# A block kernel whose fp32 weights are cast in SBUF over its first tiles, instead of in DRAM by casting DMAs

**Profiler page.** The page is one execution under the profiler, slowest core; times in us unless marked ns, Lnnn a source line. Parts: engine busy times, 40 slices in busy tenths (PEclk is TensorE's granted clock), DMA queues, the critical chain, the costliest instruction groups (busy, mean ns, idle before and its releaser), DMA issues.

```text
span 1827.1 us, 29799 instructions; the slowest of 8 cores (1809.3 to 1827.1 us)
## 1 busy us (share of the span) xinstructions
PE 1499.3 (82%) x9440; PEld 715.6 (39%) x9440; DVE 646.6 (35%) x1032; ACT 662.9 (36%) x1160; POOL 393.0 (22%) x613
## 2 busy tenths in 40 slices
PE   0434003998999989998999899989999899989996
PEld 0111001453445434543454344544454345434442
DVE  1201000543434344434353334434343434342533
ACT  1201001543255334533454335432553245333531
POOL 0201000322132223222132203221322232220412
PEclk9867556999999999999999999999999999989998
DMA  6989999564965578565956396548655775549451
GB/s 112 149 150 146 123 110 179 191 219 122 220 206 186 162 202 237 168 190 159 263 156 202 114 237 215 204 138 232 191 190 157 209 230 173 184 149 269 128 179 52
DMA packets 172550, 324.57 MB, mean 178 GB/s; under 512 B 19568, under 2 KB 60656, under 8 KB 171632
## 3 DMA queue, kind: packets, MB, share of 16 engines
q1 hardware_dynamic: 171072, 297.37, 55.5%
q0 software_dynamic: 1328, 25.30, 12.1%
HBM read 322.20 MB, written 50.86 MB: 204 GB/s over the span
## 4 chain that ended last, share of the span: by engine, by line
PE 65%; issue 6%; SPq 6%; DVE 6%; DMA 6%; another core or an unknown queue 4%; POOL 4%; ACT 3%; DVEq 0%; POOLq 0%; ACTq 0%
PE ps_pb L212 33%; PE ps_pb L263 11%; PE ps_pb L360 6%; PE ps_pb L283 6%; PE ps_pb L379 4%; SPq L990 3%; DMA sb_wn<-w_b 2%; SPq L1014 2%; DMA sb_xa<-x 2%; DVE sb_big L764 2%; ACT sb_HP L502 2%; SPq L1006 1%; PE ps_pb L297 1%; POOL sb_sso L900 1%
## 5 line engine op out<-in xcount | busy, mean ns | idle before, releaser
L212 PE MATMUL ps_pb<-sb_hT,sb_wn 128*128 128x512 bf16 x3072 | 706.2, 386 | 85.4 <-DMA sb_wn<-w_b 46.0
L212 PEld LDWEIGHTS ps_pb<-sb_hT,sb_wn 128*128 128x128 bf16 x3072 | 301.3, 99 | 453.7 <-issue 120.2
L283 PE MATMUL ps_pb<-sb_big,sb_wn 128*32 128x512 bf16 x2048 | 128.9, 394 | 132.9 <-DMA sb_wn<-w_b 122.0
L263 PE MATMUL ps_pb<-sb_wn,sb_hT 128*128 128x512 bf16 x1024 | 227.5, 383 | 9.0 <-DVE sb_u L670 8.1
L263 PEld LDWEIGHTS ps_pb<-sb_wn,sb_hT 128*128 128x128 bf16 x1024 | 100.9, 99 | 133.0 <-issue 14.5
L283 PEld LDWEIGHTS ps_pb<-sb_big,sb_wn 128*32 128x32 bf16 x2048 | 61.5, 99 | 193.2 <-issue 150.9
L955 POOL TENSOR_TENSOR sb_U<-sb_U,sb_FP 128x512 f32<-128x512 f32 x32 | 42.6, 1361 | 386.1 <-DVE sb_FP L720 386.1
L906 POOL TENSOR_TENSOR sb_yb<-sb_FP 128x512 bf16<-128x512 f32 x64 | 81.0, 1266 | 207.6 <-DVE sb_FP L784 207.6
L360 PE MATMUL ps_pb<-sb_big,sb_wn 128*128 128x512 bf16 x512 | 121.1, 379 | 5.5 <-DVE sb_big L764 5.5
L716 DVE CAST sb_HP<-sb_U 128x512 bf16<-128x512 f32 x64 | 27.4, 428 | 269.0 <-ACT sb_U L557 269.0
L212 PE MATMUL ps_pb<-sb_big,sb_wn 128*128 128x512 bf16 x512 | 119.6, 379 | 0.0
(11 more groups left out here) (94 smaller groups left out, 1614.0 us busy)
## 6 DMA issues: line engine op xcount, KB each, us to landing
sb_wn<-w_b SPq DMA_DIRECT2D x768, 256.0 KB, 4.3
sb_big<-usc SPq DMA_DIRECT2D x256, 135.0 KB, 5.2
w_b<-w POOLq DMA_DIRECT2D x22, 1024.0 KB, 48.9
sb_xa<-x SPq DMA_DIRECT2D x32, 512.0 KB, 4.7
sb_U<-x SPq DMA_DIRECT2D x32, 512.0 KB, 5.6
out<-sb_U SPq DMA_DIRECT2D x32, 512.0 KB, 6.8
usc<-sb_u SPq DMA_DIRECT2D x64, 136.0 KB, 6.8
w_b<-w POOLq DMA_DIRECT2D x4, 512.0 KB, 19.6
```

Source lines behind the costliest of these rows:

```text
L212: i = e.matmul(pb[b][:], lhsT=wap[:, kc * 128:(kc + 1) * 128], rhs=src[:, kc, :], start=(kc == 0), stop=(kc == 7))
L263: i = e.matmul(pb[b][:], lhsT=hT[:, t % 2, kc, s * 128:(s + 1) * 128], rhs=wap[:, (kc % 2) * 512:(kc % 2) * 512 + 512], start=(kc == 0), s ...
L283: i = e.matmul(pb[b][32 * g:32 * g + 32, :], lhsT=wap[:, g * 256 + j * 32:g * 256 + j * 32 + 32], rhs=u4[:, c, g, 4 * j:4 * j + 512], star ...
```

**Timings so far.**

- median of 3 runs: 1827.37 us (1824.19 to 1829.91)
- the profiled execution: 1828.7 us, span 1827.1 us
- spans of the 8 cores: 1809.3 to 1827.1 us
- PE busy: 1499.3 us (82%)
- VectorE, ScalarE, GpSimd busy: 35%, 36%, 22%
- DMA packets: 324.57 MB, mean 178 GB/s

**Reference program.**

```python
h = rms_norm(x, norm_g)
proj = h @ w_in
(c_val, c_gate, c_z, q, k, v, g_lr, g_r, m_conv, m_gla) = jnp.split(proj, IN_SPLITS, axis=-1)
# conformer_conv_branch: u = c_val * sigmoid(c_gate); causal depthwise convolution of width 31
# over positions, + conv_b; silu(layer_norm(u)) * silu(c_z); @ w_conv_out
y_conv = conformer_conv_branch(c_val, c_gate, c_z, conv_w, conv_b, conv_ln_g, conv_ln_b, w_conv_out)
z = g_lr @ gate_w2 + gate_b
log_a = jax.nn.log_sigmoid(z) / 16.0
o = gla_chunked(q, k, v, log_a)      # S_t = diag(a_t) S_{t-1} + k_t^T v_t, o_t = q_t S_t
y_gla = (rms_norm(o, gla_norm_g) * silu(g_r)) @ w_gla_out
y = sigmoid(m_conv) * y_conv + sigmoid(m_gla) * y_gla
out = rms_norm(x + y @ w_out, final_g)
```

**Patch.** The casting DMAs are gone. Weights come into five fp32 stages of SBUF (`wf`), from which VectorE (two of three) and ScalarE (one of three) cast them into the ring of bf16 slots, which has 11 slots in the first three tiles; from the fourth tile on the stages serve as ten more slots. The cast units are stored from SBUF to `w_b`, spread over the first three tiles: `stored_in` says in which tile a unit is stored, and in that tile and those before it is loaded as fp32. So 88 units come as fp32 in the first tile, 44 in the second and 16 in the third; 52, 28 and 16 units are stored in them. The eight convolution units are multiplied out on VectorE from a table of taps and stored once. Some start-up work moves: `x` is loaded first (two of its four first tiles go into another buffer), memsets and small casts go to GpSimd, and the first tile's gate projections come after its fourth weight unit. ScalarE has the same `casts` as VectorE, for the engine "A".

```diff
-CASTS = [(a, 2) for a in range(0, 8, 2)] + [(a, 4) for a in range(8, N_U, 4)]
+NB = 11
+NS = 5
+LEAD = 6
+TE = 3
+EARLY = TE * N_U
+RING = [NB + i for i in range(2 * NS)] + [(EARLY + i) % NB for i in range(NB)]
...
+def is_conv(u):
+    return 24 <= u < 32
+def stored_in(u):
+    if u < 16:
+        return 1 + u % 2
+    if u < 24:
+        return 2
+    if u < 64:
+        return 0
+    if u < 88:
+        return u % 2
+    return 1
...
+class Weights:
...
+    def __init__(self, n_tiles):
...
+        self.fresh = [g < EARLY and not is_conv(g % N_U) and stored_in(g % N_U) >= g // N_U for g in range(n)]
+        self.built = [g < N_U and is_conv(g) for g in range(n)]
+        self.slot = [g % NB if g < EARLY else RING[(g - EARLY) % len(RING)] for g in range(n)]
+        self.keep = [g < EARLY and stored_in(g % N_U) == g // N_U for g in range(n)]
...
+        for g in range(n):
+            sl = self.slot[g]
+            self.prev[g] = last.get(sl)
+            self.stores_before[g] = stored.get(sl, 0)
+            last[sl] = g
+            if self.fresh[g]:
+                k = len(staged)
+                self.stage[g], self.stage_use[g] = k % NS, k // NS + 1
+                self.engine[g] = "A" if k % 3 == 2 else "D"
+                casts[self.engine[g]] += 1
+                self.cast[g] = casts[self.engine[g]]
+                staged.append(g)
+            elif not self.built[g]:
+                landed[sl] = landed.get(sl, 0) + 1
+                self.land[g] = landed[sl]
+            if self.keep[g]:
+                stored[sl] = stored.get(sl, 0) + 1
+                self.store_no[g] = stored[sl]
+        self.staged = staged
+        self.stored_at = {g % N_U: g for g in range(n) if self.keep[g]}
...
-        wn = sb("wn", [128, NR, 1024], BF16)
+        wn = sb("wn", [128, NB, 1024], BF16)
+        wf = sb("wf", [128, NS, 1024], F32)
+        wfb = wf[:].rearrange("p s t -> p (s t)").bitcast(BF16).rearrange("p (s t) -> p s t", s=2 * NS)
...
+        def cast_done(g):
+            return (a_wc if W.engine[g] == "A" else d_wc), W.cast[g]
...
             def weights(t, uid):
                 g = t * N_U + uid
-                q.wait_ge(s_wn[g % NR], 16 * (g // NR + 1))
-                return wn[:, g % NR, :]
+                if W.fresh[g]:
+                    q.wait_ge(*cast_done(g))
+                elif W.built[g]:
+                    q.wait_ge(d_bc, uid - U_CONV(0) + 1)
+                else:
+                    q.wait_ge(s_wn[W.slot[g]], 16 * W.land[g])
+                return slot(g)
...
             for s in range(4):
                 x_transposes(0, s)
-            banks([0, 1, 2, 3, 4, 5, 7])
-            gate_in(0)
-            gate_z(0)
             for t in range(n_tiles):
                 more = t + 1 < n_tiles
                 banks([0, 1, 2, 3, 4, 5, 7])
                 for c in range(8):
                     glu(t, c)
+                    if t == 0 and c == 1:
+                        gate_in(0)
+                        gate_z(0)
                 values(t, 0)
...
+            turn_cast = {"next": 0}
+            def casts(t, uid):
+                while turn_cast["next"] < len(W.staged) and W.staged[turn_cast["next"]] <= t * N_U + uid + LEAD:
+                    g = W.staged[turn_cast["next"]]
+                    turn_cast["next"] += 1
+                    if W.engine[g] != "D":
+                        continue
+                    if W.prev[g] is not None:
+                        q.wait_ge(*unit_done(W.prev[g] // N_U, W.prev[g] % N_U))
+                    if W.stores_before[g]:
+                        q.wait_ge(s_ws[W.slot[g]], 16 * W.stores_before[g])
+                    q.wait_ge(s_wf[W.stage[g]], 16 * W.stage_use[g])
+                    e.tensor_copy(out=slot(g), in_=wf[:, W.stage[g], :]).then_inc(d_wc, 1)
+            def conv_weights(c):
+                q.wait_ge(c_cst, 16)
+                g = U_CONV(c)
+                q.wait_ge(*unit_done(0, W.prev[g]))
+                if W.stores_before[g]:
+                    q.wait_ge(s_ws[W.slot[g]], 16 * W.stores_before[g])
+                e.tensor_tensor(out=slot(g).rearrange("p (k m) -> p k m", k=32),
+                                in0=taps[:, c, :].unsqueeze(2).to_broadcast([128, 32, 32]),
+                                in1=delta.unsqueeze(1).to_broadcast([128, 32, 32]), op=ALU.mult).then_inc(d_bc, 1)
...
                         b = next_bank()
+                        casts(t, U_V(half) + s)
+                        if t == 0:
+                            conv_weights(4 * half + s)
                         if half == 0 or s % 2 == 0:
...
                 x_norm(0, s)
-            banks([0, 1, 2, 3, 4, 5, 7])
-            for _ in range(5):
-                next_bank()
+                casts(0, 2 * s - LEAD)
             for t in range(n_tiles):
                 more = t + 1 < n_tiles
                 banks([0, 1, 2, 3, 4, 5, 7])
                 for c in range(8):
+                    casts(t, U_CG(c))
                     glu(t, c)
-                    if c < 4:
+                    if t == 0 and c == 1:
+                        for _ in range(5):
+                            next_bank()
+                    if t == 0:
+                        if c >= 4:
+                            decay_scan(t, c - 4)
+                    elif c < 4:
                         decay_scan(t, c)
                     else:
                         decay_sub(t, c - 4)
+                if t == 0:
+                    for h in range(4):
+                        decay_sub(t, h)
                 chunk_decays(t)
                 values(t)
                 for c in range(8):
...
             q = Queue(e)
-            issued = [0]
-            def casts(upto):
-                while issued[0] < len(CASTS) and CASTS[issued[0]][0] < upto:
-                    a, n = CASTS[issued[0]]
-                    e.dma_start(out=w_b[a:a + n], in_=w_f[a:a + n]).then_inc(s_cast[issued[0]], 16)
-                    issued[0] += 1
+            def constants():
+                e.memset(scanm[:], 1.0).then_inc(g_cst, 1)
+                q.wait_ge(g_cst, 1)
+                e.memset(scanm[:].rearrange("p (c t) -> p c t", c=4)[:, :, 0:1], 0.0).then_inc(g_cst, 1)
+                e.memset(u[:], 0.0).then_inc(g_cst, 1)
+                e.memset(onesb[:], 1.0).then_inc(g_cst, 1)
+            def small_weights():
+                q.wait_ge(c_cst, 16)
+                e.tensor_copy(out=wglr[:], in_=cst[:, 256:512]).then_inc(g_cst, 1)
+                e.tensor_copy(out=gw2[:], in_=cst[:, 512:1024]).then_inc(g_cst, 1)
+                e.tensor_copy(out=maskb[:], in_=cst[:, 128:256]).then_inc(g_cst, 1)
...
-            casts(8)
+            constants()
             for s in range(4):
                 rsqrt_x(0, s)
-            casts(NR + 4)
...
-            loaded = [0]
+            loaded, stored = [0], [0]
 
             def load_weights(t, uid):
 
-                while loaded[0] < min(t * N_U + uid + NR, n_tiles * N_U):
+                at = t * N_U + uid
+                while loaded[0] < W.n and loaded[0] < at + (NB if loaded[0] < EARLY else len(RING)):
                     g = loaded[0]
-                    m = g % N_U
-                    if g < N_U:
-                        k = next(i for i, (a, n) in enumerate(CASTS) if a <= m < a + n)
-                        q.wait_ge(s_cast[k], 16)
-                    if g >= NR:
-                        q.wait_ge(*unit_done((g - NR) // N_U, (g - NR) % N_U))
-                    e.dma_start(out=wn[:, g % NR, :], in_=w_b[m]).then_inc(s_wn[g % NR], 16)
                     loaded[0] += 1
+                    store_weights(at)
+                    if W.built[g]:
+                        continue
+                    if W.fresh[g]:
+                        k = W.staged.index(g)
+                        if k >= NS:
+                            q.wait_ge(*cast_done(W.staged[k - NS]))
+                        e.dma_start(out=wf[:, W.stage[g], :], in_=w_f[g % N_U]).then_inc(s_wf[W.stage[g]], 16)
+                        continue
+                    if W.prev[g] is not None:
+                        q.wait_ge(*unit_done(W.prev[g] // N_U, W.prev[g] % N_U))
+                    else:
+                        for k in range(len(W.staged) - NS, len(W.staged)):
+                            q.wait_ge(*cast_done(W.staged[k]))
+                    if W.slot[g] < NB and W.stores_before[g]:
+                        q.wait_ge(s_ws[W.slot[g]], 16 * W.stores_before[g])
+                    h = W.stored_at[g % N_U]
+                    q.wait_ge(s_ws[W.slot[h]], 16 * W.store_no[h])
+                    e.dma_start(out=slot(g), in_=w_b[g % N_U]).then_inc(s_wn[W.slot[g]], 16)
+                store_weights(at)
+            def store_weights(at):
+                while stored[0] < min(at + 2, EARLY):
+                    g = stored[0]
+                    stored[0] += 1
+                    if W.keep[g]:
+                        if W.built[g]:
```

(60 more changed lines are left out.)

111 lines of the change are left out of this document (67 added, 44 removed).

**Predicted.** TensorE was taken to bound the kernel except in the first tile, there limited by transfer volume after the change. 1827 us less 210 in the first tile plus 13 given back made 1630 us, 8 times in 10 between 1598 and 1695.

**Effect.** The edit saved 5.7% of the run time.

| | before | changed |
|---|---|---|
| median | 1827.17 us (4 runs) | 1726.58 us (4 runs) |
| profiled execution, span | 1828.7, 1827.1 us | 1731.69, 1730.1 us |
| ratio of times | | 0.9432, 95% interval 0.9378 to 0.9487 |

The kernel is 5.7% faster, about 104 us, where 197 us were forecast.

The account below looks back on a forecast made before the run.

Parts of the forecast that it names:

- the side: Whole kernel: it gets faster, chance 0.96; same 0.01, slower 0.03.
- the mechanism: First tile: the change takes out waits for weights cast in DRAM and for the first normalised x.
- two terms of the sum: First tile's first output store 210 us earlier; 10 us given back in the second tile and 3 in the third.
- the waits for cast weights and for the first x: First tile: 168 us of waits for weights and 53.0 us for the first normalised x both go.
- The first tile, forecast at 252 us: First output store near 252 us: 71 MB moved in 244 us, plus some 8 us of start.
- The rate: First tile: the hardware queue's 293 GB/s while busy, applied to its 71 MB as an estimate.
- The second and third tiles, forecast to give back 13 us: Second tile moves 56 MB, 191 us at the same rate; 10 us given back there, 3 in the third.
- the unevenness: Second tile: its first 24 units are all fp32, so 10 us are given back there.
- the casts on VectorE and ScalarE would not set the end: First tile: VectorE casts at about 0.86 us each, some 50 us, don't set the end.
- The delay that the forecast allowed for: First tile: casts on VectorE can delay an eviction; no size given.
- From the fourth tile on nothing changes: Fourth tile and later: no change in time.
- The way to the other side: fp32 loads by eight cores get at most 132 GB/s: first tile 538 us, second 424, kernel near 2,120; slower 0.03.

**Why the prediction was wrong: the side and the mechanism held, two terms of the sum were too small.**

The change makes the kernel faster by 5.7% (1827 us to about 1721 us, ratio 0.9432, interval 0.9378 to 0.9487), and the forecast was 1630 us. **The main cause of the gain is that the first of the eight tiles ("tile 0") no longer waits for weights that DMAs cast in DRAM: its first output store went from 462 to 293 us. What is missing to the forecast are two terms of the sum: in the profiled execution tile 0 gave 40 us less than forecast, and the two tiles behind it gave back 57 us more, 97 of the 101 us by which this execution (1731.69 us) missed; the middle one of the three runs missed by 91. The main cause of both is the volume of fp32 weights, 512 KB for each weight unit of 128 x 1024, in stretches in which the DMA engines are already full. With half of every fp32 load left out, and all loads, casts and waits otherwise as they were, the kernel took 0.9089 of the time before, 63 us less than the changed kernel.** That run also takes out bytes which the forecast had counted, so it shows what sets these tiles and not how much of the miss is bytes.

Point by point:

- **That the waits for cast weights and for the first x would go** was right. In the changed kernel no wait of TensorE for a DRAM cast is left, and its first matmul starts at 10.6 us instead of 38.5.
- **The first tile, forecast at 252 us, was 293.** The rate was right: 293 GB/s was assumed while busy, 298 measured. The volume was not. 71 MB were counted for the tile's own needs (its parts add up to nearly 72); 79 MB moved in the first 290 us. 99 fp32 units were loaded by then, 88 of this tile and 11 of the next (5.8 MB), and constants came too. At the forecast's own rate and start the 79 MB make 279 us. The rest is time in which the engines were not full: they were busy for 92% of the 290 us, and for 72% from 250 us on. A tile's bill in a pipelined kernel is what is issued until its end, not what it consumes.
- **The second and third tiles, forecast to give back 13 us, gave back 70** (236.8 and 222.8 us, where a steady tile takes 195). This is the step that failed most. 56 MB over 195 us looked affordable for the second, and the unevenness was seen but not worked out. The fp32 units of these tiles are not spread over them: 24, then 16, stand in the first 24, where the convolution input is stored and loaded four times and the tile before is written out. That stretch took 73 and 65 us, with 18 MB each and a DMA share (busy part of the DMA engines) of 0.97 and 0.96, where a steady tile needs 36 us. In the first of them the engines also passed only 255 GB/s while busy, not the 293 assumed. Behind it the share was 0.59 and 0.58 (350 to 400 and 400 to 450 us); loads run only some ten units ahead. The average of a tile hid it.
- **TensorE's clock was left out of the sum.** Over the second tile it was granted 0.89 of full speed against 0.99 in a steady one, and was busy for 200 us with work that takes 184; that is 16 of the tile's 43 extra us, and idle time is the other 27. In the stretch with the waits the clock was 0.71, between the two levels of 1.2 and 2.4 GHz. Behind a gap of 4.6 us matmuls took 316 ns each there, and 219 in a steady tile. But the clock was low before the first gap too: 95 matmuls without one took 264 ns each. So not all of the 16 us come from starving TensorE, and what set the clock at the start of the stretch is open. Tile 0 has the same term: 225 us busy at 0.87, where the forecast counted 195, and with half of each fp32 load left out 208 us at 0.95.
- **That the casts on VectorE and ScalarE would not set the end** held for the casting work. With half of each cast left out the kernel took 0.9335 of the time before (0.9294 to 0.9376), 7 to 18 us less than changed; the casts had been idle for 140 and 169 us before loads. The forecast of 0.86 us a cast was on the high side of the 0.73 measured on VectorE and under the 1.06 on ScalarE. The delay that the forecast allowed for is there in another form: casts stand in VectorE's program in front of work that TensorE needs sooner, and wait there for their load. That held TensorE for 12 us in tile 0 (6.65 and 5.28 before the masking of the scores). No run moves the casts.
- **Too few loads under way was not it.** With four fp32 buffers in SBUF instead of five, so at most four such loads under way, the ratio was 0.9439, and the median load landed in 7.9 us instead of 9.5.
- **"From the fourth tile on nothing changes"** was right: 194.4 us.
- **The way to the other side**, fp32 loads at no more than 132 GB/s and a kernel near 2,120 us, did not come about: the first tile moved 275 GB/s on average. Its two terms add up to some 2,132 us, and it had left out the third tile, whose 45 MB would take 345 us at that rate.

There is a second, smaller cause that the forecast did not have: the ring of weight buffers has 11 slots in the first three tiles where it had 18. With all units stored in the first tile, so that the second and third load only bf16, these still took 210 us each, and TensorE waited about 11 us a tile for loads. With a 21-slot ring from the second tile on as well, they took 196.5 and 197.4, and the kernel 0.9174 of the time before instead of 0.9285. Over the eight cores' averages the second and third tile together lie 62 us above two steady ones in the changed kernel, 24 us with all units stored in the first tile, and 3 us with the long ring too. That the short ring costs by not reaching over the waits of SyncE, which issues all transfers, for the store of the convolution input is read from the trace (18.6 us of such waits in 60 us) and not isolated there. In the changed kernel as it stands, taking most of those waits away changed nothing that can be told from noise (0.9407, interval 0.9371 to 0.9443). Neither half the bytes nor the spread stores were tried with the long ring, so what the short ring costs in the changed kernel stays open.

Spreading the stores over three tiles was thus itself a loss: with all stored in the first tile and the ring left alone the ratio was 0.9285 (0.9245 to 0.9325). Spreading saves the first tile 11.5 MB of stores, and only 14 to 23 us, and makes the next two load 60 units at twice the size. Everything stored at once, with the long ring following, is better by 2.6% of the time before (0.9174 against 0.9432).

The Trainium skill, page "DMA: Bandwidth & Descriptors", section Specifications, gives some 358 GB/s of HBM per core. This case did not reach it: 298 GB/s while busy over 290 us of the changed kernel, 255 over the 73 us at the start of its second tile, and 330 in the best 35 us looked at. For this mix of 4 KB, 2 KB and smaller packets the figures of the traces are the ones to plan with.

**What to carry to other kernels.**

Where DMA is the limit, cost a change by stretches, each with its own bytes, TensorE time and busy share; a tile's average of 0.78 hid a stretch at 0.97, and a prefetch of ten units did not carry slack from one end of the tile to the other. Price TensorE's time there at the clock that such a stretch had, not at the steady one. Work spread out to relieve the first tile must weigh what it adds to the others: here a unit not stored yet is loaded at twice the size. Where an engine prepares buffers ahead of time, look at what stands behind that work in its program. And when a buffer is traded for another, ask which waits in the issuing queue its depth used to cover.

**What the runs showed of the hardware.**

All eight cores streaming fp32 weights got 275 to 279 GB/s each on average over 290 us, 296 to 310 while busy, near the 293 of the hardware queue over the whole run before. The rate is not one number: 255 GB/s while busy in the 73 us in which 4 KB packets of weights mixed with the convolution input's small ones and the output's, 330 in the 35 us below. A shorter queue of loads (four instead of five) shortened the median landing by a sixth (9.5 to 7.9 us) and left the throughput nearly as it was (79.4 and 78.4 MB in 290 us).

TensorE's granted clock also fell without waits. In the changed kernel's profiled run, 215 to 250 us, on a core of the first die and one of the second (columns as in the stretches above):

```profile
215.00:250.00 35.00, 35.00 (x158) 15.61 (x157) 18.38 (x26) 13.45 (x18) 8.14 (x9) 0.81 0.97 318
...
215.00:250.00 35.00, 29.97 (x159) 13.26 (x157) 16.41 (x23) 14.97 (x20) 9.08 (x10) 1.00 1.01 330
```

Core 1 was busy without a gap at 0.81, and core 5 did the same work (158 and 159 matmuls) in 30 us at 1.00. All four cores of the first die stood at 0.81 in this stretch, and the other three of the second at 0.90 and 0.91. 0.81 of 2.4 GHz is neither of the two levels. The Trainium skill, page "TensorE: Matmul & The Clock Gate", section "Seeing it yourself", tells of a current limiter that takes a die to 13/16 when three of its cores run dense matmuls, and holds it while the load lasts. The value agrees. That it holds as long as the load lasts does not: from 752 to 946 us all eight cores were busy for 183 to 184 of 194 us, at 0.97 to 0.99. What else trips it no run here shows.
